# An HGRN2 and RWKV-7 block on eight cores: x loads moved ahead, squares added by VectorE, small products behind a quarter, own tiles ended sooner, the gate in a bank of its own

**Profiler page.** How to read it: one execution, slowest core, us unless ns; L and a number is a source line. 1 busy time by engine, 2 the same in 40 slices (tenths; PEclk the granted TensorE clock), 3 DMA queues, 4 the chain that set the end, 5 groups by cost and what they waited for, 6 DMA issues and landing times. The chain is left out here.

```text
span 1137.6 us, 29292 instructions; the slowest of 8 cores (1117.0 to 1137.6 us)
## 1 busy us (share of the span) xinstructions
PE 1028.3 (90%) x12272; PEld 821.3 (72%) x12272; DVE 761.3 (67%) x1185; ACT 588.4 (52%) x1066; POOL 179.0 (16%) x246
## 2 busy tenths in 40 slices
PE   6887969989989999998999997888778998999997
PEld 6665757777766777776677775887777886888885
DVE  5656868779776787887768766674675453454453
ACT  4655656655555665655656655344443344244332
POOL 8423112123011133120202201000011100000000
PEclk9889989999989999999999999998898998999999
DMA  6355445944344545334344444555332296545510
GB/s 149 102 139 148 130 121 140 220 125 129 88 136 109 141 129 158 108 89 134 100 143 121 112 131 136 120 148 136 88 89 76 67 269 220 192 151 212 207 52 37
DMA packets 222322, 150.82 MB, mean 133 GB/s; under 512 B 29040, under 2 KB 212848, under 8 KB 222192
## 3 DMA queue, kind: packets, MB, share of 16 engines
q1 hardware_dynamic: 222192, 148.95, 47.0%
HBM read 120.48 MB, written 28.44 MB: 131 GB/s over the span
## 5 line engine op out<-in xcount | busy, mean ns | idle before, releaser
L73 PE MATMUL r_bank<-rows_hi,r_w_hi 128*128 128x512 f32 (+2 forms) x648 | 274.7, 424 | 19.5 <-ACT rows_hi L63 5.3
L75 PE MATMUL r_bank<-rows_hi,r_w_lo 128*128 128x512 f32 (+2 forms) x648 | 249.6, 385 | 0.0
L74 PE MATMUL r_bank<-rows_lo,r_w_hi 128*128 128x512 f32 (+2 forms) x648 | 249.3, 385 | 0.0
L73 PEld LDWEIGHTS r_bank<-rows_hi,r_w_hi 128*128 128x128 f32 x648 | 127.1, 196 | 53.3 <-issue 20.9
L75 PEld LDWEIGHTS r_bank<-rows_hi,r_w_lo 128*128 128x128 f32 x648 | 127.1, 196 | 24.1
L74 PEld LDWEIGHTS r_bank<-rows_lo,r_w_hi 128*128 128x128 f32 x648 | 127.8, 197 | 21.2 <-issue 4.5
L68 DVE TENSOR_TENSOR r_w_lo<-rows_raw,r_w_hi 128x1024 fp32r<-128x1024 f32 x81 | 105.1, 1297 | 45.8 <-ACT r_w_hi L63 45.6
L1057 ACT ACTIVATE r_ys<-r_bank 128x256 f32<-128x256 f32 x160 | 51.9, 376 | 83.5 <-PE r_bank L698 83.5
L63 ACT ACTIVATE r_w_hi<-rows_raw 128x1024 fp32r<-128x1024 f32 x81 | 85.5, 1056 | 5.7 <-DMA rows_raw<-in_w_in_dram 5.7
L73 PE MATMUL f_bank<-f_up_hi,f_hT_hi 128*128 128x512 f32 x176 | 71.6, 407 | 0.3 <-DVE f_hT_lo L68 0.3
L75 PE MATMUL f_bank<-f_up_hi,f_hT_lo 128*128 128x512 f32 x176 | 69.6, 395 | 0.0
(11 more groups left out here) (286 smaller groups left out, 2121.4 us busy)
## 6 DMA issues: line engine op xcount, KB each, us to landing
rows_raw<-in_w_in_dram SPq DMA_DIRECT2D x81, 512.0 KB, 4.8
f_up_raw<-in_ffn_w_dram SPq DMA_DIRECT2D x22, 1024.0 KB, 7.5
channels<-in_x_t_dram SPq DMA_DIRECT2D x16, 512.0 KB, 7.8
s_rw<-r_out_bk SPq DMA_DIRECT2D x16, 512.0 KB, 6.1
r_hg_ch<-s_hg SPq DMA_DIRECT2D x16, 512.0 KB, 6.1
rows_raw<-in_ffn_w_dram SPq DMA_DIRECT2D x6, 1024.0 KB, 10.5
f_dn_raw<-in_ffn_w_dram SPq DMA_DIRECT2D x5, 1024.0 KB, 10.4
s_rw<-r_out_v SPq DMA_DIRECT2D x16, 256.0 KB, 4.4
```

The costliest lines, as they stand in the source:

```text
L73: eng.matmul(out, lhs[0], rhs[0], start=first, stop=False)
L74: eng.matmul(out, lhs[0], rhs[1], start=False, stop=False)
L75: return eng.matmul(out, lhs[1], rhs[0], start=False, stop=last)
```

**Starting point.**

| | us |
|---|---|
| median of 3 runs (lowest, highest) | 1140.3 (1138.0, 1165.0) |
| the profiled execution, device time | 1139.3 |
| its span, first to last instruction, core 6 | 1137.6 |
| spans of all eight cores | 1117.0 to 1137.6 |
| TensorE busy in core 6's span | 1028.3 |

**Task.**

```
h = x * rsqrt(mean(x*x) + eps) * norm1_w
proj = h @ w_in           # q, f, i, g of HGRN2 (512 each); r, k, v (512 each), dw, da (64 each), dg (128) of RWKV-7
# RWKV-7, 8 heads of 64
p = p + (shift(p) - p) * mix
w = -softplus(-(w0 + tanh(dw) @ w2)) - 0.5;  decay = exp(-exp(w))
a = sigmoid(a0 + da @ a2);  g = sigmoid(dg) @ g2
kk = k*k_k / max(sqrt(sum_over_head((k*k_k)**2)), 1e-12);  k = k * (1 + (a-1)*k_a)
S = S*w + (S @ -kk) (kk*a)^T + v k^T;  y = S @ r          # token by token
y = (groupnorm(y) * ln_w + ln_b + bonus) * g
# HGRN2, 4 heads: S = diag(f) S + (1-f) i^T, o = S^T q, rmsnorm(o) * silu(g)
out = x + concat(o_hg, y) @ w_out, then the feed-forward
```

**Patch.**

**What it does.** (1) The x loads, squares and adds go into other slots, VectorE makes the adds. (2) On TensorE the quarter of the big product comes ahead of the small one in its slot. (3) On a block's first step the weights of the slot "first" are split in n3, after the last x quarter. (4) SyncE's weight loads come after a slot's stores and x loads. (5) Each own tile has two slots, w and w': begun in slot w+1, ended and stored in (w+1)'. dg is multiplied before the slot "store". One slot fewer at the end. (6) n = 10 uses HEAD. (7) In the core's own steps minus r goes to a view of `out["v"]`, and the gate's product to bank 0. (8) VectorE makes its masks one step sooner.

```diff
@@ -281,13 +281,14 @@
     OWN_STEPS = 3
-    X_LOADS = ((0, "f0"), (0, "i2"), (1, "v0"), (1, "i2"))
-    X_SQUARES = ((0, "i2"), (1, "k1"), (1, "i2"), (2, "k3"))
-    X_ADDS = ((), (1, "v1"), (2, "k1"), (2, "v1"))
+    X_LOADS = ((0, "v0"), (0, "f1"), (0, "i2"), (1, "k2"))
+    X_SQUARES = ((0, "i3"), (1, "k3"), (1, "f3"), (2, "k3"))
+    X_ADDS = ((), (1, "v2"), (2, "k2"), (2, "v2"))
     X_SCALES = ((3, "k1"), (3, "k2"), (3, "k3"), (3, "v2"))
     own_names = [(kind + str(p)).replace("dg0", "dg") for _, kind, p, _ in tiles[W0:]]
-    own_names += ["end0", "end1"]
-    OWN_CUT = (0, 5, 10, 15)
+    own_names += ["end0"]
+    own_ends = [name + "'" for name in own_names]
+    OWN_CUT = (0, 5, 10, 14)
@@ -298,8 +299,8 @@
             return []
-        own = own_names[OWN_CUT[s - STEPS]:OWN_CUT[s - STEPS + 1]]
-        return ["first", "store"] + own if s == STEPS else own
+        own = [q for name in own_names[OWN_CUT[s - STEPS]:OWN_CUT[s - STEPS + 1]] for q in (name, name + "'")]
+        return ["first", own[0], "store"] + own[1:] if s == STEPS else own
@@ -309,7 +310,7 @@
         read = {"k0": "dwda" if p == 0 else "", "v0": "k", "f0": "v", "i0": "f"}.get(name, "")
-        if name == "first" and s > 0:
+        if name == ("n3" if p == 0 else "first") and s > 0:
             b, p, read = (s - 1) // UNITS, (s - 1) % UNITS, "i"
@@ -323,7 +324,7 @@
             return FULL
-        if n == -2:
+        if n in (-2, FIRST - 4):
             return HEAD
@@ -384,7 +385,7 @@
         ry = sb("ry", [P, U, 2, 64])
-        rneg = ry[:, :, :, :].rearrange("p a b c -> p (a b) c")
+        rneg = [ry[:, :, :, :].rearrange("p a b c -> p (a b) c"), out["v"][:, :].rearrange("p (a c) -> p a c", c=64)]
         bon = sb("bon", [P, H])
@@ -521,6 +522,10 @@
             return n - FIRST
+        def minus_r(n):
+            return rneg[1 if is_own(n) else 0]
@@ -594,11 +599,8 @@
                 b, p = s // UNITS, s % UNITS
-                loads_up_to(due[0])
-                if split_at(s, name) >= 0:
-                    due[0] = split_at(s, name) + SLOTS
-                if s >= STEPS and name in own_names and own_names.index(name) >= 2:
-                    own_store(W0 + own_names.index(name) - 2)
+                if name in own_ends[1:]:
+                    own_store(W0 + own_ends.index(name) - 1)
                 if (p, name) in X_LOADS and b < LAST and s < STEPS:
@@ -616,6 +618,9 @@
                                  out_bk[:, :, :, :].rearrange("p (t c) k i -> p t (c k i)", t=BT)).then_inc(st_rw, 16)
+                loads_up_to(due[0])
+                if split_at(s, name) >= 0:
+                    due[0] = split_at(s, name) + SLOTS
@@ -786,8 +791,6 @@
                     pe.wait_ge(ADVE.sem, ADVE.at(n, "sc1"))
-                    if is_own(n - 1):
-                        pe.wait_ge(OBDVE.sem, OBDVE.at(o(n - 1), "gy"))
                 else:
@@ -817,7 +820,7 @@
                     for q in range(2):
-                        last = mm(b8[RU][ROWS[q ^ c], U + u], pb[n % 3][ROWS[q], c * U + u], rneg[ROWS[q], c * U + u])
+                        last = mm(b8[RU][ROWS[q ^ c], U + u], pb[n % 3][ROWS[q], c * U + u], minus_r(n)[ROWS[q], c * U + u])
                 last.then_inc(BPE.sem, BPE.one(f"u{c}"))
@@ -939,6 +942,8 @@
                     product(b, "dwda", 0, int(name[1]), 4)
+                if name[0] in "kvfi" and name != "first":
+                    product(b, name[0], p, int(name[1]), 4)
                 if name == "v0":
@@ -961,8 +966,6 @@
                     pe.matmul(SMALL[:, :], headsum[:, :], t["kk"][:, :], start=True, stop=True).then_inc(RPE.sem, RPE.one("ss"))
-                if name[0] in "kvfi" and name != "first":
-                    product(b, name[0], p, int(name[1]), 4)
@@ -1028,8 +1031,10 @@
                     pe.wait_ge(loaded_o, 48)
-                    pe.wait_ge(BDVE.sem, BDVE.at(n, "a1"))
-                    mm(bank[RU][:, :], sdg, g2[:, :]).then_inc(OBPE.sem, OBPE.one("gate"))
+                    for g in range(2):
+                        pe.wait_ge(GDVE[g].sem, GDVE[g].at(NT - 1, "T8"))
+                    pe.wait_ge(OBDVE.sem, OBDVE.at(o(n) - 1, "gy"))
+                    mm(bank[0][:, :], sdg, g2[:, :]).then_inc(OBPE.sem, OBPE.one("gate"))
                 elif name == "g1":
@@ -1045,7 +1050,7 @@
             for _ in range(34):
-                mm(bank[0][:, 0:P], ones[:, :], ident[:, :])
+                mm(bank[1][:, 0:P], ones[:, :], ident[:, :])
@@ -1183,12 +1188,10 @@
                 if s >= STEPS:
-                    if name in own_names:
-                        w = W0 + own_names.index(name)
-                        if w - 2 >= W0:
-                            own_ended(w - 2)
-                        if W0 <= w - 1 < NW:
-                            own_begun(w - 1)
+                    if name in own_names[1:]:
+                        own_begun(W0 + own_names.index(name) - 1)
+                    elif name in own_ends[1:]:
+                        own_ended(W0 + own_ends.index(name) - 1)
                     weights_up_to(split_at(s, name))
@@ -1327,9 +1330,9 @@
                     act.wait_ge(BPE.sem, BPE.at(n - 1, "u1"))
-                    if is_own(n - 1):
-                        act.wait_ge(OBDVE.sem, OBDVE.at(o(n - 1), "gy"))
-                    copy(rneg[:, half[0]], b8[RU][:, 0:U], BACT, "R0", -1.0)
+                    if n == FIRST:
+                        act.wait_ge(st_rw, STEPS * 48)
+                    copy(minus_r(n)[:, half[0]], b8[RU][:, 0:U], BACT, "R0", -1.0)
                 elif name == "turn":
@@ -1343,7 +1346,7 @@
                     act.wait_ge(BPE.sem, BPE.at(n, "r1"))
-                    copy(rneg[:, half[1]], b8[RU][:, 0:U], BACT, "R1", -1.0)
+                    copy(minus_r(n)[:, half[1]], b8[RU][:, 0:U], BACT, "R1", -1.0)
                     if full:
@@ -1356,6 +1359,8 @@
                     act.wait_ge(OBPE.sem, OBPE.at(o(n), "y1"))
+                    act.wait_ge(OBDVE.sem, OBDVE.at(o(n) - 1, "gy"))
+                    act.wait_ge(BPE.sem, BPE.at(FIRST - 1, "u1"))
                     for par in range(2):
@@ -1395,7 +1400,7 @@
         def _(dve):
-            begin(dve, [rows.LO, NSC, NLO, LDVE, RDVE, HDVE, XDVE, YDVE, TDVE, ADVE, *GDVE, *CDVE, BDVE, HDVES, OBDVE])
+            begin(dve, [rows.LO, NADD, NSC, NLO, LDVE, RDVE, HDVE, XDVE, YDVE, TDVE, ADVE, *GDVE, *CDVE, BDVE, HDVES, OBDVE])
             ahead = [0]
@@ -1508,6 +1513,13 @@
                 last.then_inc(NSC.sem, NSC.one(f"x{j}"))
+            def add_squares(b, j):
+                dve.wait_ge(NSQ.sem, NSQ.at(b, f"s{j}"))
+                tt(sums[:, :, :], sums[:, :, :], squares[:, :, :], ALU.add, NADD, f"a{j}")
+                if j == PAIRS - 1:
+                    dve.wait_ge(NADD.sem, NADD.at(b, f"a{j}"))
+                    tt(sums[:, 0], sums[:, 0], sums[:, 1], ALU.add, NADD, "a")
@@ -1558,14 +1570,14 @@
                 if s >= STEPS:
-                    if name in own_names:
-                        w = W0 + own_names.index(name)
-                        if w - 2 >= W0:
-                            own_ended(w - 2)
-                        if W0 <= w - 1 < NW:
-                            own_begun(w - 1)
+                    if name in own_names[1:]:
+                        own_begun(W0 + own_names.index(name) - 1)
+                    elif name in own_ends[1:]:
+                        own_ended(W0 + own_ends.index(name) - 1)
                     weights_up_to(split_at(s, name))
                     return
+                if (p, name) in X_ADDS and b < LAST:
+                    add_squares(b + 1, X_ADDS.index((p, name)))
                 if (p, name) in X_SCALES and b < LAST:
@@ -1771,7 +1783,7 @@
                     dve.wait_ge(OBPE.sem, OBPE.at(o(n), "gate"))
-                    tt(oh[:, o(n), W:D].rearrange("p (a b) -> p a b", a=H), b8[RU], ry8, ALU.mult, OBDVE, "gy")
+                    tt(oh[:, o(n), W:D].rearrange("p (a b) -> p a b", a=H), b8[0], ry8, ALU.mult, OBDVE, "gy")
                     dve.wait_ge(OBACT.sem, OBACT.at(o(n), "oe"))
@@ -1788,7 +1800,7 @@
             for n in range(-LEAD, NT):
-                if n == -2:
+                if n == -3:
                     dve.wait_ge(masks_made, MASKS)
@@ -1804,7 +1816,7 @@
         def _(pool):
-            begin(pool, [NADD, LPOOL, RPOOL, BPOOL, HPOOL, OBPOOL])
+            begin(pool, [LPOOL, RPOOL, BPOOL, HPOOL, OBPOOL])
             make_constants(pool)
@@ -1858,20 +1870,11 @@
-            def add_squares(b, j):
-                pool.wait_ge(NSQ.sem, NSQ.at(b, f"s{j}"))
-                tt(sums[:, :, :], sums[:, :, :], squares[:, :, :], ALU.add, NADD, f"a{j}")
-                pool.wait_ge(NADD.sem, NADD.at(b, f"a{j}"))
-                if j == PAIRS - 1:
-                    tt(sums[:, 0], sums[:, 0], sums[:, 1], ALU.add, NADD, "a")
             def project_slot(s, name):
...
                 own = b == LAST
-                if (p, name) in X_ADDS and b < LAST:
```

(1 more changed line is left out.)

**Forecast.** TensorE's own work plus about 109 us of holes was taken to bound the kernel. Terms summed to 41.8 us, taking the profiled 1139.3 us to 1097.5, given as 1098 us, range 1082 to 1122.

**Outcome.** The edit saved 3.8% of the run time.

| | before | after |
|---|---|---|
| median (lowest, highest), us | 1140.3 (1138.0, 1165.0) | 1096.0 (1093.9, 1099.7) |
| the profiled execution, device time | 1139.3 | 1094.4 |
| its span, its slowest core | 1137.6, core 6 | 1092.7, core 5 |

The ratio is 0.962, with a 95% interval from 0.958 to 0.966: 43 us less. A few executions are longer at a lower granted clock on one die (by its time the 1165.0 is one of them), and the ratios, the means and the medians further down leave them out. Forecast were 1098 us and a range from 1082 to 1122.

A forecast was written before the change was run, and what follows sets the result against it.

The forecast's parts named there:

- x loads, squares: Earlier x loads end ScalarE's two waits at squares, 9.2 us, plus 2.7 and 1.0 of slow clock: 12.9 us.
- adds: Moving GpSimd's adds to VectorE stops them slowing its subtractions and delaying masks: 4.0 us, between -4 and +5.5.
- small products: A quarter of the big product ahead shortens three decay product waits and ends two on the state add: 6.8 us.
- order: At a new block, copies come ahead of the weight split and stores ahead of weight loads: 3.4 us.
- own tiles: In the core's own steps, slots reordered and tiles ended sooner: 10.7 us, bounds 0 and 20.
- gate, minus r: Step 15's first product need not wait for step 14's gated output: 3.0 us plus 1.0 of clock, 4.0.
- s_rw wait: Step 10: TensorE's 5.9 us wait for s_rw's return is filled or covered, with 2.4 of slow clock.
- 2.7 of the state add: TensorE's two waits on the state add, 2.7 us together, go with the quarter ahead.
- rival 4: Mixed steps: 36 small products each hand 1.36 us on to their readers, 49 us lost, 1146 us; chance 0.06.
- new wait at y2: Step 10: VectorE's dg part ahead of the second scores' makes TensorE wait about 3.5 us (0 to 4.5).
- waits for banks and splits: Own tiles ended sooner remove bank waits, 2.2 and 2.0 us, and half the split waits, 1.7: 5.9 us.
- Rival 1: The own stage gives nothing, VectorE's queue reopening each closed hole at the next mask: 1109 us; chance 0.20.

The follow-up runs named there:

- the change again: The changed kernel once more, unedited, as reference for the other runs; 1095.1 us, ratio 0.963 to the kernel before.
- x whole back: Changed kernel with x loads, squares and adds at their old slots and the adds on GpSimd again; 1105.6 us, ratio 0.973.
- small products ahead: Changed kernel with each small product of the mixing parameters ahead of its slot's quarter again; 1105.9 us, ratio 0.973.
- two quarters: Changed kernel with the small products for a, the exponential and the sums of squares one quarter later still; 1093.2 us, ratio 0.962.
- order back: Changed kernel with the input weight split at slot 'first' and SyncE's weight loads ahead of its other work again; 1098.1 us, ratio 0.966.

**Why the prediction was right, and where its terms were not.**

The time was 2 us from the forecast, and the direction, the stages and nearly all the waits came as said. But several terms were mis-sized, and what cancelled them was not foreseen, so that the sum came this near is partly luck.

| term | predicted | alone | in groups |
|---|---|---|---|
| x loads, squares | 12.9 | 7.2 | 12.2 with the adds |
| adds | 4.0 | 5.1 | |
| small products | 6.8 | 10.3 | 10.3 |
| order | 3.4 | 3.6 | 13.0 with own and gate |
| own tiles | 10.7 | 2.8 | |
| gate, minus r | 4.0 | 0.8 | |
| sum | 41.8 | 29.8 | 35.5 |

All together they are worth 40.2 on this measure. So some 10.4 us belong to no part alone. As the error of the change again enters each of the six costs, this number is good to no better than 6 us, and the stage table has to bear it out: 4.7 us of step 10 come back with order, own tiles and gate together and with none of them alone (the s_rw wait with its clock; 5.8 by the means), and at the start 17.6 us less 7.6, 2.4 and 2.3 leaves 5.3 (4.7 by the means). There the waits at the exponential's readers are 9.2 us in the kernel before (core 5: 7.4 at L955, 1.8 at L963) and 3.3 with x whole back and the small products behind their quarter (2.6 and 0.7): a square that is late costs TensorE less when it has a quarter more in hand. In the mean of the eight cores, between 50 and 125 us, these waits are 8.2 before, 4.0 with x whole back, 1.7 with the small products ahead and 0.4 in the change, so 2.9 us of waiting need both. That the 4.7 are these with their clock is the likeliest reading of the traces; no run had x and the small products back together, and part (8) of the change was never taken back.

*x loads.* Right in mechanism: no square waits for x of a later block. The size counted the whole waits of the earlier trace rows to this term, of which the quarter ahead of the small products covers a part.

*Adds.* The row of the 2.74 us subtraction carried the term, and the runs bear it out, a little larger and in a place that was not named, a weight split. By the Trainium skill, "Perfetto Trace Analysis", Optimizing Scalar/DVE Operations, moving work between these two engines might not help, which gave 0; here it helped by 5.1 us.

*Small products.* The 1.36 us at each wait and the 2.7 of the state add came as worked out. The term was mis-sized by the clock behind the waits of 2.7 us, which I had left out: in step 6 of core 5, 1.7 us. Their readers took nothing, so rival 4 was wrong for one quarter; two quarters show its mechanism at 0.3 to 0.6 us a step.

*Order.* 3.6 for 3.4, but by luck. In the stages the start gives 2.1 for 1.5, and the two block starts 3.9 for 1.9, since the clock behind the copies was left out; the wait of the scores in step 12, which the prediction lacks, goes with 2.4 in steps 11 to 13 that take part of it back. Its share of the s_rw wait in step 10 was taken for 0; it is one of two cures of it.

*Own tiles.* This is the step that failed. The s_rw wait fell and the new wait at y2 came with the size said (3.56 for 3.5), but its own slow clock was left out: 0.50 for 5.1 us, 2.5 us, which gives back the 2.4 taken off elsewhere. The waits for banks and splits came to 3.4 for 5.9. And the first cure of the s_rw wait, the order, was already in: with both cures in place neither is worth much alone. Rival 1, that the own stage gives nothing, was wrong (steps 10 to 15 gave 7.9 us), but part of its reason holds: when the y2 wait was taken away the time came back at the next masks, and at a weight split.

*Gate.* The next late was ScalarE's key copy, as said, but its wait is 2.6 us and not the 1.1 that 4.1 less 3.0 leaves. What waits is the turn of step 15 and not u0, and the clock behind it falls to 0.64: 0.8 us by the means, 1.9 by the stage and 2.3 by the two waits, in place of 4.0.

**What to carry to other kernels.**

Before parts of a change are added up, look for waits that two of them cure: such a wait counts once, whichever part is named for it. A wait that the change itself makes costs its clock too, so price it as the waits that are taken away. Where parts are taken back one by one, a part's cost can hide two effects of opposite sign, as the order's did, so read it by stages and on every core. And an operation split over two engines has two queues: move it only to where both have nothing awaited behind it.

**What the runs showed of the hardware that was not expected.**

The granted clock does not follow from the length of the wait alone. Behind a wait of 1.3 us it stayed at 1.00 (a stretch from 513.3, changed kernel). Behind one of 2.7 us it was 0.67 for 5.2 us on one core with the small products ahead, and 1.00 behind the same wait on another core of that run and on core 5 of the kernel before. Behind 3.56 us and 6.17 us it was 0.50, behind 4.54 us (core 6, from 745.5, changed kernel) 0.59, and behind two waits of 1.32 and 1.45 us with 1.2 us of work between them 0.72 (from 497.4, order back). What else decides stays open: these runs were not made to tell it apart.

Beside GpSimd's adds, VectorE's instructions with one tensor operand grew as well. In the run with the adds on GpSimd (an add at 212.93, core 5):
```profile
214.64 0.96 DVE L1487 TENSOR_SCALAR r_t_e<-r_t_e 128x512 f32<-128x512 f32 x1
215.52 0.68 DVE L1493 TENSOR_TENSOR r_out_bk<-r_t_ak,r_t_qq 128x512 f32<-128x512 f32 x1
```
```profile
240.05 1.51 DVE L1487 TENSOR_SCALAR r_t_e<-r_t_e 128x512 f32<-128x512 f32 x1
```
It takes 0.41 us undisturbed. Both times it ends 0.3 us behind the end of GpSimd's add (the second is the add of 1.36 us at 239.92). At 79.19 it began ahead of the add and took 0.41. Around 213 the four instructions between it and the start of the add were not delayed: a masked copy (0.77) and three transposes (0.43 to 0.44). The Trainium skill, "SBUF — State Buffer", Who interferes with whom, counts operations of VectorE with one operand that use both its ports among those that exclude GpSimd; the 0.96 in place of 0.41 fits that.
